# First loads of a two-layer encoder kernel: one queue in order of use, two weight pieces in halves, tables in two parts

## The diff under test

The mask and the tables leave GpSimd's queue, but for one mask row. The sync queue now brings: the first half of piece 0, x block 0, the first half of piece 1, x blocks 1 to 3, the second halves of both pieces, x blocks 4 to 7, the part of the tables that the convolution needs (424 of 845 columns), pieces 2 and 3, the other 127 mask rows, the rest of the tables, and then the other pieces. ScalarE and VectorE split pieces 0 and 1 by halves in the same order; VectorE instead of GpSimd subtracts for piece 2. TensorE waits for the tables only where it first uses them, and for the second halves at x block 4.

```diff
--- before.py
+++ after.py
@@ -98,6 +98,7 @@
 WARM_AT_START, WARM_IN_CONV, WARM_IN_NORM, WARM_IN_TURNS = 20, 9, (18, 18, 18, 11, 11), 2
 WARM_IN_SOFTMAX = 6
 PIECE = 1024
+HALF = PIECE // 2
 RAW = 4
 RING = 4
 LEAD = RING - 1
@@ -138,7 +139,7 @@
 
 def low_on_vector(p):
 
-    return p < 2 or p >= B_O + RING and p % 2 == 1
+    return p < 3 or p >= B_O + RING and p % 2 == 1
 
 
 LOW_COUNT = {True: [0], False: [0]}
@@ -229,6 +230,11 @@
         raw_landed = [sem(f"raw_landed{i}") for i in range(RAW)]
         x_landed = [sem(f"x_landed{i}") for i in range(KT)]
         tables_landed = sem("tables_landed")
+        more_tables_landed = sem("more_tables_landed")
+        half_landed = [sem(f"first_half_landed{p}") for p in range(2)]
+        half_hi = sem("first_half_hi")
+        half_lo = sem("first_half_lo")
+        mask_row_landed = sem("mask_row_landed")
         mask_landed = sem("mask_landed")
         dist_landed = sem("dist_landed")
         out_stored = sem("out_stored")
@@ -362,10 +368,26 @@
             def load_x(k):
                 sp.dma_start(XR[:, k, :], x_dram[:, k, :]).then_inc(x_landed[k], 16)
 
-            for p in range(N_PIECES):
-                if p == 2:
-                    for k in range(1, KT):
-                        load_x(k)
+            def first_half(p):
+                sp.dma_start(raw[:, p, 0:HALF], w_dram[p, :, 0:HALF]).then_inc(half_landed[p], 16)
+
+            def second_half(p):
+                sp.dma_start(raw[:, p, HALF:PIECE], w_dram[p, :, HALF:PIECE]).then_inc(raw_landed[p], 16)
+
+            first_half(0)
+            load_x(0)
+            first_half(1)
+            for k in range(1, KT // 2):
+                load_x(k)
+            second_half(0)
+            second_half(1)
+            for k in range(KT // 2, KT):
+                load_x(k)
+            sp.dma_start(tab[:, 0:C_FFN], tab_dram[:, 0:C_FFN]).then_inc(tables_landed, 16)
+            for p in range(2, N_PIECES):
+                if p == RAW:
+                    sp.dma_start(mask[1:P, :], mask_dram[1:P, :]).then_inc(mask_landed, 16)
+                    sp.dma_start(tab[:, C_FFN:N_TAB], tab_dram[:, C_FFN:N_TAB]).then_inc(more_tables_landed, 16)
                 if p == B_K + 6:
                     sp.wait_ge(w_used, B_K)
                     sp.dma_start(dist[:], dist_dram).then_inc(dist_landed, 16)
@@ -374,8 +396,6 @@
                     sp.wait_ge(w_lo[low_on_vector(q)], LOW_COUNT[low_on_vector(q)][q + 1])
                 n = piece_width(p)
                 sp.dma_start(raw[:, p % RAW, 0:n], w_dram[p, :, 0:n]).then_inc(raw_landed[p % RAW], 16)
-                if p == 0:
-                    load_x(0)
             for k in range(KT):
                 sp.wait_ge(*((applied, KT * ORDER[4] + k // 2 + 1), (out_v, k // 2 + 1))[k % 2])
                 sp.dma_start(out_dram[:, k, :], XR[:, k, 0:NQ]).then_inc(out_stored, 16)
@@ -389,8 +409,7 @@
             pool.memset(ones[:], 1.0).then_inc(ones_set, 1)
             pool.memset(inv[:], 0.0).then_inc(row_zeroed, 1)
             pool.memset(off[:], 0.0).then_inc(row_zeroed, 1)
-            pool.dma_start(mask[:], mask_dram).then_inc(mask_landed, 16)
-            pool.dma_start(tab[:], tab_dram).then_inc(tables_landed, 16)
+            pool.dma_start(mask[0:1, :], mask_dram[0:1, :]).then_inc(mask_row_landed, 16)
 
             def low(p):
                 if not low_on_vector(p):
@@ -598,6 +617,10 @@
                     if k == 0:
                         for j in range(2):
                             wait_bank(g + j)
+                        if p == 0:
+                            pe.wait_ge(half_lo, 2)
+                    if k == (KT // 2 if p == 0 else 0):
+                        for j in range(2):
                             wait_piece(p + j)
                     if 2 * n > 512:
                         pe.wait_ge(*x_high_of(use)(k))
@@ -732,6 +755,8 @@
             def join_sums(c):
 
                 out = bank[TURN_OUT[c % 2]][:, 0:T]
+                if c == 0:
+                    pe.wait_ge(tables_landed, 16)
                 pe.wait_ge(tap_added, POOL_BEFORE[c + 1] - (c + 1))
                 pe.matmul(out, ident, pool_acc[:, c % 2, :], start=False, stop=False)
                 pe.wait_ge(taps_done, c + 1)
@@ -748,7 +773,6 @@
 
             pe.wait_ge(zeros_set, 1)
             stay_warm(WARM_AT_START)
-            pe.wait_ge(tables_landed, 16)
 
             for c in range(KT):
                 if c == 0:
@@ -1075,12 +1099,24 @@
 
             act.wait_ge(zeros_set, 1)
             load_table(ACT.Sigmoid)
-            high(0)
+
+            def high_first_half(p):
+                act.wait_ge(half_landed[p], 16)
+                act.activation(WH[:, p, 0:HALF], raw[:, p, 0:HALF], ACT.Copy).then_inc(half_hi, 1)
+
+            def high_second_half(p):
+                act.wait_ge(raw_landed[p], 16)
+                act.activation(WH[:, p, HALF:PIECE], raw[:, p, HALF:PIECE], ACT.Copy).then_inc(w_hi, 1)
+
+            high_first_half(0)
             for k in range(KT):
+                if k == KT // 2:
+                    high_second_half(0)
+                    high_second_half(1)
                 act.wait_ge(x_landed[k], 16)
                 act.activation(XH[:, k, :], XR[:, k, :], ACT.Copy).then_inc(x_hi, 1)
                 if k == 0:
-                    high(1)
+                    high_first_half(1)
             for p in range(2, LEAD):
                 high(p)
             act.wait_ge(tables_landed, 16)
@@ -1448,17 +1484,31 @@
                 else:
                     norm(ln)
 
-            low(0)
+
+            def low_first_half(p):
+                dve.wait_ge(half_hi, p + 1)
+                dve.tensor_tensor(WL[:, p, 0:HALF], raw[:, p, 0:HALF], WH[:, p, 0:HALF].bitcast(F32), ALU.subtract
+                                  ).then_inc(half_lo, 1)
+
+            def low_second_half(p):
+                dve.wait_ge(w_hi, p + 1)
+                dve.tensor_tensor(WL[:, p, HALF:PIECE], raw[:, p, HALF:PIECE], WH[:, p, HALF:PIECE].bitcast(F32),
+                                  ALU.subtract).then_inc(w_lo[True], 1)
+
+            low_first_half(0)
             for k in range(KT):
+                if k == KT // 2:
+                    low_second_half(0)
+                    low_second_half(1)
                 dve.wait_ge(x_hi, k + 1)
                 dve.tensor_tensor(XL[:, k, :], XR[:, k, :], XH[:, k, :].bitcast(F32), ALU.subtract).then_inc(x_lo, 1)
                 if k == 0:
-                    low(1)
+                    low_first_half(1)
                 if k == KT - 3:
-                    dve.wait_ge(mask_landed, 16)
+                    dve.wait_ge(mask_row_landed, 16)
                     dve.tensor_scalar(closed[:], mask[0:1, :], -1.0, MASKED_OUT, ALU.add, ALU.mult).then_inc(closed_set, 1)
+            low(2)
             dve.wait_ge(tables_landed, 16)
-            dve.tensor_scalar(sink_neg[:], tab[:, C_SINK:C_SINK + 3 * NKV], -1.0, None, ALU.mult).then_inc(sink_negated, 1)
 
 
 
@@ -1509,6 +1559,8 @@
                     token_stats(0, c - 2)
                 last_sum_of = last[0]
             token_stats(0, KT - 2)
+            dve.wait_ge(more_tables_landed, 16)
+            dve.tensor_scalar(sink_neg[:], tab[:, C_SINK:C_SINK + 3 * NKV], -1.0, None, ALU.mult).then_inc(sink_negated, 1)
             last_sum(KT - 1, last_sum_of)
             token_stats(0, KT - 1)
             norm(0)
```

## What the kernel has to compute

```python
def conformer_conv(x, w_pw1, b_pw1, w_dw, b_dw, g_n, b_n, w_pw2, b_pw2):
    h = x @ w_pw1 + b_pw1
    a, gate = jnp.split(h, 2, axis=-1)
    h = a * jax.nn.sigmoid(gate)
    h = depthwise_conv(h, w_dw, b_dw)          # width 31
    h = jax.nn.silu(layer_norm(h, g_n, b_n))
    return h @ w_pw2 + b_pw2

# layer 0: conformer_conv, layer 1: windowed grouped-query attention
x = layer_norm(DEEPNORM_ALPHA * x + mix, ...)
f = conv_ffn(x, ffn_w_up[i], ffn_w_dw[i], ffn_b_dw[i], ffn_w_down[i])
x = layer_norm(DEEPNORM_ALPHA * x + f, ...)
```

## Where the time went without the edit

| | before |
|---|---|
| time, median of 3 runs (lowest to highest) | 766.11 us (765.59 to 767.18) |
| time of the profiled execution | 764.87 us |
| its span on the slowest core (all cores) | 763.1 us (759.6 to 763.1) |
| TensorE busy | 739.8 us, 97% |
| VectorE busy | 515.4 us, 68% |
| ScalarE busy | 408.9 us, 54% |
| GpSimd busy | 455.5 us, 60% |
| tables, one load by GpSimd's queue | 432.5 KB, 9.7 us to landing |
| mask, one load by GpSimd's queue | 227.0 KB, 8.7 us to landing |
| x blocks, eight loads by the sync queue | 227.0 KB each, 10.6 us to landing (median) |

### Profiler output for the unedited kernel

How to read it: one execution, slowest core, us unless ns; L and a number is a source line. 1 busy time by engine, 2 the same in 40 slices (tenths; PEclk the granted TensorE clock), 3 DMA queues, 4 the chain that set the end, 5 groups by cost and what they waited for, 6 DMA issues and landing times. The chain is left out here.

```text
span 763.1 us, 11434 instructions; the slowest of 8 cores (759.6 to 763.1 us)
## 1 busy us (share of the span) xinstructions
PE 739.8 (97%) x4182; PEld 668.0 (88%) x4182; DVE 515.4 (68%) x1043; ACT 408.9 (54%) x718; POOL 455.5 (60%) x298
## 2 busy tenths in 40 slices
PE   6999999899999999999999999999998899999996
PEld 4878877499999999999999999999667799999994
DVE  3468998693698888888882211156744678888664
ACT  4656777552254444444444322225665579888543
POOL 1588996575488777755536454548732556564641
PEclk9999999999999999999999999999999899999999
DMA  8521121023243333333333333346402457777771
GB/s 247 162 57 55 56 82 57 27 83 113 85 135 114 111 120 119 116 112 111 104 104 109 120 103 114 113 124 181 139 1 70 152 167 266 233 266 242 196 233 36
DMA packets 28248, 96.07 MB, mean 126 GB/s; under 512 B 3139, under 2 KB 5187, under 8 KB 28194
## 3 DMA queue, kind: packets, MB, share of 16 engines
q1 hardware_dynamic: 28050, 94.68, 40.0%
q0 software_dynamic: 144, 0.68, 0.3%
HBM read 94.67 MB, written 0.68 MB: 125 GB/s over the span
## 5 line engine op out<-in xcount | busy, mean ns | idle before, releaser
L399 POOL TENSOR_TENSOR w_lo<-raw_pieces,w_hi 128x1024 fp32r<-128x1024 f32 (+1 forms) x140 | 331.8, 2374 | 240.1 <-ACT w_hi L884 239.7
L884 ACT ACTIVATE w_hi<-raw_pieces 128x1024 fp32r<-128x1024 f32 (+1 forms) x178 | 183.8, 1036 | 89.5 <-PE bank L557 55.2
L555 PE MATMUL bank<-x_hi_lo,w_hi 128*128 128x426 f32 (+1 forms) x456 | 165.2, 362 | 0.0
L556 PE MATMUL bank<-x_hi_lo,w_hi 128*128 128x426 f32 (+1 forms) x456 | 163.8, 359 | 0.0
L557 PE MATMUL bank<-x_hi_lo,w_lo 128*128 128x426 f32 (+1 forms) x456 | 163.7, 359 | 0.0
L560 PE MATMUL bank<-x_hi_lo,w_hi 128*128 128x332 f32 (+1 forms) x413 | 116.4, 353 | 1.1 <-DVE x_hi_lo L1576 1.1
L561 PE MATMUL bank<-x_hi_lo,w_lo 128*128 128x166 f32 (+1 forms) x413 | 100.6, 244 | 0.0
L555 PEld LDWEIGHTS bank<-x_hi_lo,w_hi 128*128 128x128 f32 x456 | 85.8, 188 | 5.2 <-issue 1.2
L557 PEld LDWEIGHTS bank<-x_hi_lo,w_lo 128*128 128x128 f32 x456 | 85.9, 188 | 4.5
L556 PEld LDWEIGHTS bank<-x_hi_lo,w_hi 128*128 128x128 f32 x456 | 85.9, 188 | 3.9
L560 PEld LDWEIGHTS bank<-x_hi_lo,w_hi 128*128 128x128 f32 x413 | 79.7, 193 | 3.1 <-DVE x_hi_lo L1576 1.7
(11 more groups left out here) (157 smaller groups left out, 1348.7 us busy)
## 6 DMA issues: line engine op xcount, KB each, us to landing
raw_pieces<-pieces SPq DMA_DIRECT2D x162, 512.0 KB, 3.6
raw_pieces<-pieces SPq DMA_DIRECT2D x16, 384.0 KB, 3.9
x_now<-x_t SPq DMA_DIRECT2D x8, 227.0 KB, 10.6
dist_sb<-distance SPq DMA_DIRECT2D x1, 884.5 KB
y_t<-x_now SPq DMA_DIRECT2D x8, 83.0 KB, 2.6
tables_sb<-tables POOLq DMA_DIRECT2D x1, 432.5 KB, 9.7
mask_sb<-token_mask POOLq DMA_DIRECT2D x1, 227.0 KB, 8.7
```

The lines of the kernel that those rows point to most:

```text
L399: pool.tensor_tensor(WL[:, p % RING, 0:n], raw[:, p % RAW, 0:n], WH[:, p % RING, 0:n].bitcast(F32), ALU.subtract).then_inc(w_lo[False], 1)
L555: pe.matmul(out, wh, x[:, 0], start=first, stop=False)
L556: pe.matmul(out, wh, x[:, 1], start=False, stop=False)
L884: act.activation(WH[:, p % RING, 0:n], raw[:, p % RAW, 0:n], ACT.Copy).then_inc(w_hi, 1)
```

## On the chip

Change in run time: +0.54%.

The changed kernel took 769.45 to 772.07 us in four executions, the kernel before 765.22 to 767.18 us in five; the ratio is 1.0054 (95% interval 1.004 to 1.0068), some 4.1 us more.

A forecast was written before the change was run, and what follows sets the result against it. TensorE, busy for 97% of the span, was taken to bound the kernel; the third tile starting 4.6 to 5.1 us earlier gave 766.1 - 4.9 = 761.2 us, range 759.4 to 763.9 us.

The forecast's parts named there:

- TensorE would start right behind its warm-up, at about 8 us: First real matmul: waits only for first weight halves and first x block, so starts at about 8 us instead of 12.65.
- The third tile would start at 20.0 to 20.5 us: Third tile on TensorE: starts at 20.0 to 20.5 us instead of 25.13, 4.6 to 5.1 us less.
- What TensorE gains at the start reaches the end, since every later stage hangs on the one before: Whole kernel after the start: TensorE's early gain carries through to the end, 4.9 us less.
- The later mask, second table part and fifth piece would cost nothing: VectorE's first taps: these later loads delay them, but VectorE has 7.00 us to spare, so no time was added.
- The way to a slower kernel: Early loads: one queue with smaller transfers stays near 144 GB/s, split at 26.7 us, kernel 767.7 us; slower: 0.04.
- its 1.6 us: Third weight piece: 442 KB fewer ahead of it, 1.6 us at 278 GB/s, so conversion at 17.6 us instead of 19.19.

## Looking back

### Why the prediction was wrong

4.9 us less was forecast, and 4.1 us more was measured (ratio 1.0054). The main cause is one load of the change: 127 rows of the mask in a single transfer of the sync queue. Its packets went one by one for 10.15 us, and it landed 18.6 us after its issue. With 128 rows in that load, and a buffer of its own for the row that is wanted early, but nothing else altered, the kernel took 759.15 us, 6.1 us less than the kernel before (765.29 us on that chip).

Point by point:

- **TensorE would start right behind its warm-up, at about 8 us: right.** It started at 7.68 us, with the clock at 1.00 from 0 to 15 us, where it had been 0.77 from 10 to 15.
- **The third tile would start at 20.0 to 20.5 us: right**, if a little cautious: it started at 19.41 us on the slowest core, 19.4 to 20.8 us over all. The third piece was cast at 17.04 us (17.6 expected).
- **What TensorE gains at the start reaches the end, since every later stage hangs on the one before: right as a mechanism, and undersized.** In the kernel whose mask load had 128 rows 6.1 us arrived, against the 4.9 us forecast. VectorE's product of gate and value for the third pair of tiles came there at 47.16 us in the mean of the cores, against 52.73 us before, 5.6 us earlier; where the rest arose is not shown.
- **The later mask, second table part and fifth piece would cost nothing, since VectorE has 7.00 us to spare (its wait for TensorE at 52 us): this is the step that failed.** The term was put at nothing by VectorE's spare time alone; neither was the landing time of the mask worked out, nor who else waits for it. GpSimd waits for it ahead of its first subtraction, so that the weights of the fourth tile hung on it: ready at 30.39 us, not at about 24.5. The slack that counted was TensorE's next piece, not VectorE's. The fifth piece, held up behind the same load to 29.80 us, would alone have kept TensorE waiting until 33.88 us (30.70 us with 128 rows, without a wait), as the run showed in which GpSimd's wait was moved behind its work in the convolution (a core's span was 763.7 us in the mean, 6.4 us above that with 128 rows on the same chip).
- **The way to a slower kernel was seen elsewhere**, in one queue that stays at 144 GB/s. It did not: it moved 233 GB/s from 5 to 10 us and 262 GB/s from 10 to 15 us. The 767.7 us given for that way lie near the measured time by chance. Its 3057 KB also leave out the third piece itself, another 512 KB and so some 3.6 us more at 144 GB/s; and the tables have 865 columns, not 845, so that 446 KB instead of 442 KB fewer lay ahead of the third piece, which leaves its 1.6 us as they are.

Why slower, and not merely as fast as before: the slow load makes the fourth tile start at 30.39 us on the slowest core, nearly where it was (30.19 us). The early start only turned into 5.76 us of idle time, and behind them fifteen matmuls ran at half clock (granted clock 0.50 from 30 to 36 us), which cost 15 x 0.171 = 2.6 us. With the 0.2 us of the start that is most of the 3.11 us by which VectorE's product for the third pair of tiles came late (55.34 instead of 52.23 us). All eight cores had such idle time, 3.9 to 6.0 us, and then a lower clock (0.72 to 0.86 from 28 to 40 us, where it had been 1.00); in their mean the product came 2.06 us late. With the slow load alone put into the kernel before, the idle times were 0.9 to 3.5 us and the kernel lost 1.7 us (ratio 1.0022); its core with 3.50 us of idle time fell to half clock and reached the third pair of tiles 1.89 us after one that had idled for 2.20 us, kept the full clock and started the fourth tile 0.81 us later.

That the load is slow neither for its size nor for its place is shown by the run with the same 127 rows as 1 and 126: GpSimd, which waits for both, went on at 20.82 us instead of 28.01 us, and the spans fell to 756.9 to 759.1 us. The packets of one load were under way one at a time with 127 rows (two at the seams), up to ten at once with 126, and up to seven or eight with 128. The rule itself, that the count of rows has to be divisible for a transfer to be spread, is on the page "DMA: Bandwidth & Descriptors" of the Trainium skill (section "Why a DMA increments its semaphore by 16 and not by 1"); three counts were tried here, 126, 127 and 128, and all agree with it. The slow load is also the only large one that starts at row 1 (the one of 126 rows starts at row 2); no run here parts that from the number.

What stays open: how the early loss grows to the whole. In the mean of the eight cores the changed kernel is 2.06 us late at the third pair of tiles, 3.2 us at the norm at 600 us, and 4.7 us at the end. Between the first two, a granted clock of 0.86 to 0.88 instead of 1.00 from 550 to 562 us goes with 1.5 us: it shows on seven of the eight cores after the change and on two before, but also on six with 128 mask rows, so the slow load is not what makes it. The last stage, behind that norm, took 160.8 us before, 162.3 us after and 160.0 us with 128 rows, and 161.7 us in the mean of six cores when the rows came as 1 and 126; why it varies is not shown.

### What to carry to other kernels

A load that is made smaller by one row can land much later: ask of each transfer not only how many bytes it has, but also by what its number of rows can be divided; where one row is wanted early, give it a buffer of its own and still load all the rows. When loads are reordered, list every engine that waits for each of them, in program order, also the waits that stand ahead of their first use: an engine with other work behind such a wait passes the delay on. And an early start that runs into a later wait can be worse than none, since the idle time may cost TensorE its clock.

### What the hardware showed that was not expected

- A load of 127 rows, whose packets went one after another, moved 1816 bytes every 0.081 us, 22.5 GB/s; 128 rows of the same size were through in 3.76 us instead of 10.15.
- It held up the queue behind it, in two places. The sync queue's next issue took 8.93 us instead of 0.65, and the piece issued after that was cast at 29.80 us, 1.8 us after the mask had landed, against 22.27 us with 128 rows.
- TensorE's granted clock was 0.50 from 30 to 36 us behind 5.76 us without work. With the slow load in the kernel before it was so on a core behind 3.50 us, at a cost of 2.6 and 2.7 us; there it stayed at 1.00 on cores behind 2.07 and 2.20 us, and was 0.86 from 28 to 40 us on two behind 1.93 and 2.04 us.
